# Roots by Newton steps, other banks and a later tap block in a transformer stack of three mixers, a convolution and a recurrence

**Profile.** How to read it: one execution, slowest core, us unless ns; L and a number is a source line. 1 busy time by engine, 2 the same in 40 slices (tenths; PEclk the granted TensorE clock), 3 DMA queues, 4 the chain that set the end, 5 groups by cost and what they waited for, 6 DMA issues and landing times.

```text
span 2068.2 us, 22984 instructions
## 1 busy us (share of the span) xinstructions
PE 1982.2 (96%) x9254; PEld 1563.3 (76%) x9254; DVE 1187.0 (57%) x1879; ACT 759.4 (37%) x1044; POOL 0.2 (0%) x4
## 2 busy tenths in 40 slices
PE   5899888999999999999999999999999999999997
PEld 4577677788888866577888888787877778888886
DVE  4236554766565468857665654466767856343444
ACT  4665544433232321244232323333344444232231
POOL 0000000000000000000000000000000000000000
PEclk9999889999999999999999999999999999999998
DMA  6112211254554233412545542211111122222211
GB/s 230 56 61 82 102 42 47 93 205 176 203 197 173 98 103 106 147 61 106 205 169 203 203 174 90 104 69 62 60 43 61 42 102 85 99 102 102 100 64 41
DMA packets 41249, 231.01 MB, mean 112 GB/s; under 512 B 6260, under 2 KB 7060, under 8 KB 15544
## 3 DMA queue, kind: packets, MB, share of 16 engines
q1 hardware_dynamic: 40760, 229.00, 30.5%
q10 hardware_dynamic: 384, 0.55, 0.1%
HBM read 218.74 MB, written 2.11 MB: 107 GB/s over the span
## 4 chain that ended last, share of the span: by engine, by line
PE 81%; DVE 4%; ACT 1%; issue 1%; DVEq 0%; ACTq 0%
PE ps L657 21%; PE ps L658 21%; PE ps L659 21%; PE ps L1140 2%; PE ps L705 2%; PE ps L1045 2%; PE ps L1173 1%; PE ps L694 1%; PE ps L691 1%; PE ps L690 1%; PE ps L1161 1%; DVE cy L2259 1%; PE ps L913 1%; PE ps L891 1%; PE ps L1103 1%
## 5 line engine op out<-in xcount | busy, mean ns | idle before, releaser
L657 PE MATMUL ps<-hh,wh 128*128 128x512 f32 x1370 | 559.2, 408 | 9.8 <-DVE wl L1830 2.9
L658 PE MATMUL ps<-hl,wh 128*128 128x512 f32 x1370 | 538.7, 393 | 0.0
L659 PE MATMUL ps<-hh,wl 128*128 128x512 f32 x1370 | 538.6, 393 | 0.0
L1830 DVE TENSOR_TENSOR wl<-raw,wh 128x2048 fp32r<-128x2048 f32 (+2 forms) x186 | 340.6, 1834 | 159.8 <-ACT wh L139 159.7
L139 ACT ACTIVATE wh<-raw 128x2048 fp32r<-128x2048 f32 (+2 forms) x166 | 282.7, 1706 | 334.4 <-PE ps L659 258.0
L657 PEld LDWEIGHTS ps<-hh,wh 128*128 128x128 f32 x1370 | 260.7, 190 | 81.2 <-issue 24.8
L659 PEld LDWEIGHTS ps<-hh,wl 128*128 128x128 f32 x1370 | 260.0, 190 | 56.0
L658 PEld LDWEIGHTS ps<-hl,wh 128*128 128x128 f32 x1370 | 260.9, 190 | 52.0 <-issue 3.1
L1904 DVE SCALAR_TENSOR_TENSOR xT<-ps,mod,xT 128x512 f32<-128x512 f32 x80 | 59.7, 749 | 161.1 <-PE ps L659 155.9
L657 PE MATMUL ps<-ffnHh,wh 128*128 128x512 f32 x256 | 99.6, 389 | 0.0
L658 PE MATMUL ps<-ffnHl,wh 128*128 128x512 f32 x256 | 99.6, 389 | 0.0
(11 more groups left out here) (377 smaller groups left out, 2653.0 us busy)
## 6 DMA issues: line engine op xcount, KB each, us to landing
raw<-in_m SPq DMA_DIRECT2D x64, 1024.0 KB, 4.9
raw<-in_ada SPq DMA_DIRECT2D x48, 1024.0 KB, 4.7
raw<-in_ffn SPq DMA_DIRECT2D x32, 1024.0 KB, 6.9
raw<-in_hin SPq DMA_DIRECT2D x20, 1024.0 KB, 4.8
raw<-in_win SPq DMA_DIRECT2D x10, 1024.0 KB, 6.9
raw<-in_cin SPq DMA_DIRECT2D x8, 1024.0 KB, 5.1
cus<-cu SPq DMA_DIRECT2D x112, 66.0 KB, 2.0
xT<-in_xT SPq DMA_DIRECT2D x16, 256.0 KB, 4.5
```

What stands on the lines that cost most here:

```text
L657: pe.e.matmul(out, wh[:, k, c], xh(k), start=i == 0, stop=False)
L658: pe.e.matmul(out, wh[:, k, c], xl(k), start=False, stop=False)
L659: t = pe.e.matmul(out, wl[:, k, c], xh(k), start=False, stop=i == n - 1)
L1830: t = dve.e.tensor_tensor(P.WL[p % NSPLIT][:, k, :], P.raw[n % NRAW][:, k, :], P.WH[p % NSPLIT][:, k, :].bitcast(F32), ALU.subtract)
```

**Timings so far.**

| what | value |
|---|---|
| time, median of 3 runs | 2067.98 us (2061.73 to 2071.97) |
| profiled execution: its own time | 2069.99 us |
| its span | 2068.2 us, mean granted clock 0.983 |
| TensorE busy | 1982.2 us, 96% |
| VectorE, ScalarE busy | 1187.0 us (57%), 759.4 us (37%) |
| last attention jobs, 245 to 350 us: TensorE busy, clock | 90.75 us of 105, 0.87 |
| output projection of the mixers, 350 to 395 us | 39.74 us of 45, 0.89 |
| start of the convolution, 735 to 770 us | 32.05 us of 35, 0.90 |
| its middle, 770 to 855 us | 83.15 us of 85, 0.98 |
| its end, 855 to 900 us | 45.00 us of 45, 1.00 |

**Task.**

```python
def first_block(...):
    h = rms_norm(x, norm1_w)
    cols = split_cols(h @ w_in, IN_SIZES)
    y_a = short_conv_mixer(...)          # group 0
    y_b = nsa_mixer(...)                 # group 1
    y_c = mla_mixer(...)                 # group 2
    y_d = stick_breaking_mixer(...)      # group 3
    y = concatenate([y_a, y_b, y_c, y_d]).reshape(B, S, N_GROUPS, GROUP_WIDTH)
    y = rms_norm(y, out_norm_w).reshape(B, S, D)
    x = x + y @ w_out
    x = x + square(relu(rms_norm(x, norm2_w) @ ffn_w1)) @ ffn_w2

def conformer_conv(h, w_in, dw_w, dw_b, ln_g, ln_b, w_out):
    a, gate = split(h @ w_in, 2)
    u = a * sigmoid(gate)
    y = depthwise_conv(u, dw_w, width=31) + dw_b
    y = silu(layer_norm(y, ln_g, ln_b))
    return y @ w_out
```

**Patch.** In the mixers, the two roots of the norms that go through ScalarE's Ln and Exp now take both functions from one table and add a Newton step on VectorE; their steps are spread over the attention turns 32 to 41 instead of standing in a stretch of their own; the NSA jobs run from the last rows to the first; output blocks 6 and 7 are finished as whole projections ahead of blocks 0 to 5, and some results go to other banks. In the convolution there are three buffers instead of two for the gated input, its shifted copies and the tap weights; TensorE's taps of a block come one block later; the root of the layer norm is taken on 128 columns with a seed and a Newton step; the low part of a weight slab is made inside the tap loop; the output projection starts with four blocks at once. One run of filler is taken out and one shortened from 20 matmuls to 3.

```diff
-TABLES = {ACT.Exp: "exp_and_others", ACT.Ln: "natural_log",
+TABLES = {ACT.Exp: "natural_log_exp_and_others", ACT.Ln: "natural_log",
...
-CO_TURNS = {46: 0, 48: 1, 54: 2, 62: 3}
+CO_TURNS = {40: 3, 46: 2, 54: 1, 62: 0}
...
     J = behind(jobs(0, 64), *((22 + 4 * i, ("gsq", 2, i)) for i in range(4)))
+    J[32].insert(0, ("brs", 0))
+    J = behind(J, (33, ("yrt",)), (33, ("kcn",)), (33, ("kct",)), (34, ("yrs",)), (34, ("ysc", 1)), (35, ("bre",)), (35, ("csoft",)), (35, ("gt", 4)),
+               (36, ("yhl",)), (36, ("brs", 1)), (36, ("gte", 4)), (36, ("gt", 5)), (37, ("gte", 5)), (37, ("ysc", 2)), (37, ("cl",)),
+               (38, ("cexp",)), (38, ("gt", 6)), (39, ("cw",)), (39, ("gte", 6)), (39, ("gt", 7)), (40, ("cT",)), (40, ("gte", 7)),
+               (41, ("cTe",)))
     out = [x for turns in zip(chunk(0, 8), chunk(1, 8)) for t in turns for x in t]
     out += [x for t in chunk(2) for x in t]
     out += interleave((prep, 23), (one, 36))
-    out += interleave((J[:16], 16), (two, 12))
+    out += J[0] + J[1] + two[0] + two[1] + interleave((J[2:16], 14), (two[2:], 8))
     out += [("zeros",), ("bl", 0), ("bl", 1)]
-    out += interleave((J[16:35], 19), (three, 34))
-    alone = [[("brs",)], [], [("bre",)], [("kct",)], [], [("csoft",)], [("cl",), ("gt", 4)], [("gte", 4), ("cexp",), ("gt", 5)],
-             [("cw",), ("gte", 5)], [("cT",), ("gt", 6)], [("cTe",), ("gte", 6)], [("gt", 7)], [("gte", 7)]]
-    out += interleave((J[35:48], 13), (alone, 13))
+    out += interleave((J[16:32], 16), (three, 26))
+    out += [x for t in J[32:38] for x in t]
     passes = [[("wo", c, q)] for c in range(8) for q in range(6)]
-    passes = behind(passes, *((6 * c + 6, ("wor", c)) for c in range(7)))
-    early, late = passes[:-9], passes[-9:]
-    out += interleave((J[48:], 19), (early, len(early)))
-    out += [("grs",)] + [x for t in late[:5] for x in t] + [("gt", 2), ("gt", 3), ("gte", 2), ("gte", 3)]
-    return out + [x for t in late[5:] for x in t] + [("wor", 7)]
+    passes = behind(passes, *((6 * c + 6, ("wor", c)) for c in range(6)))
+    early, late = passes[:-12], passes[-12:]
+    out += interleave((J[38:], 29), (early, len(early)))
+    out += [("grs",)] + [x for t in late[:8] for x in t] + [("gt", 2), ("gt", 3), ("gte", 2), ("gte", 3)]
+    return out + [x for t in late[8:] for x in t]
...
-        self.i = r // 4 if k < 32 else r // 8
+        self.i = r // 4 if k < 32 else 3 - r // 8
...
+def pe_first_two(pe, P, name, slabs, keys, banks):
+
+
+    Z, PS = P.Z, P.PS
+    ps = [P.split_pos[P.index[slab]] for slab in slabs]
+    out = []
+    for x, key in enumerate(keys):
+        b, before = P.banks.claim_mm(key) if x < 2 else P.banks.claim(key, banks[x - 2])
+        pe.wait_ge(Z.evac[b], before)
+        out.append((PS[b][:, :], P.WH[ps[x // 2] % NSPLIT], P.WL[ps[x // 2] % NSPLIT], slice(128 * (x % 2), 128 * (x % 2) + 128)))
+    for k in range(KC):
+        high, low = P.hh[:, k, :], P.hl[:, k, :]
+        pe.wait_ge(Z.hh, HH[name] + k + 1)
+        for x, (o, wh, wl, c) in enumerate(out):
+            pe.wait_ge(Z.wlo, ps[x // 2] + 1)
+            pe.e.matmul(o, wh[:, k, c], high, start=k == 0, stop=False)
+            pe.e.matmul(o, wl[:, k, c], high, start=False, stop=False)
+        pe.wait_ge(Z.hl, HL[name] + k + 1)
+        for x, (o, wh, wl, c) in enumerate(out[0:2]):
+            t = pe.e.matmul(o, wh[:, k, c], low, start=False, stop=k == KC - 1)
+            if k == KC - 1:
+                t.then_inc(Z.full[P.banks.bank(keys[x])], 1)
+    for x in (2, 3):
+        o, wh, wl, c = out[x]
+        for k in range(KC):
+            t = pe.e.matmul(o, wh[:, k, c], P.hl[:, k, :], start=False, stop=k == KC - 1)
+        t.then_inc(Z.full[P.banks.bank(keys[x])], 1)
+    for x in range(2):
+        P.spent[ps[x]] = P.banks.full(keys[2 * x + 1])
...
 def pe_out(pe, P, name, need):
-    for c in range(8):
-        if c == 0:
-            pe_first(pe, P, name, (name, 0), [(name, m) for m in range(2)])
-        elif c > 1:
-
-            pe_whole(pe, P, (name, c), (name, c // 2), c % 2, need, bank={2: 2, 3: 7}.get(c))
+    pe_first_two(pe, P, name, [(name, 0), (name, 1)], [(name, c) for c in range(4)], (2, 5))
+    for c in range(4, 8):
+        pe_whole(pe, P, (name, c), (name, c // 2), c % 2, need)
...
     pe_first(pe, P, "conv", ("cin", 0), [("ca", 0), ("cb", 0)])
     def taps(j):
-        i = j % 2
-        b, before = banks.claim(("tap", j), 4 + i)
+        i = j % 3
+        b, before = banks.claim(("tap", j), 4 + j % 2)
         pe.wait_ge(Z.evac[b], before)
-        pe.wait_ge(Z.u4[i], 256 * (j // 2 + 1))
+        pe.wait_ge(Z.u4[i], 256 * (j // 3 + 1))
         pe.wait_ge(Z.dg, j + 1)
         n = GROUPS[j]
         for q in range(n):
@@ -1046,23 +1106,28 @@
                        stop=q == n - 1)
         t.then_inc(Z.full[b], 1)
 
-    for j in range(KC):
-        if j < 7:
-            pe_whole(pe, P, ("ca", j + 1), ("cin", j + 1), 0, normed(P, "conv"), bank=2 if j == 0 else None)
-            if j == 1:
-                taps(0)
-            if j == 6:
-                total("mean", 2, P.acc[:, :], (Z.ysum, 5), True, True)
-            pe_whole(pe, P, ("cb", j + 1), ("cin", j + 1), 1, normed(P, "conv"), bank=3 if j == 0 else None)
-        if j == 7:
-            pe_idle(pe, P, "copies", 7, 12)
-            total("dev", 6, C.y[:, 6, :], (Z.yc, 7), True, False)
+    for j in range(7):
+        pe_whole(pe, P, ("ca", j + 1), ("cin", j + 1), 0, normed(P, "conv"), bank=2 if j == 0 else None)
+        if j == 6:
+            total("mean", 2, P.acc[:, :], (Z.ysum, 4), True, True)
+        pe_whole(pe, P, ("cb", j + 1), ("cin", j + 1), 1, normed(P, "conv"), bank=3 if j == 0 else None)
         if j:
-            taps(j)
-    total("var", 3, P.acc[:, :], (Z.vs, 6), True, False)
+            taps(j - 1)
+    taps(6)
+    taps(7)
+    total("dev", 6, C.two[:, :], (Z.two, 1), True, False)
+    fold("devf", 7, C.two, (Z.two, 1), True, False)
+    fold("var", 4, P.acc, (Z.vs, 6), True, False)
+    fold("devf", 7, C.y[:, 7, :], banks.evac(("tap", 7)), False, True)
+    fold("var", 4, C.sq[2], (Z.var_sq, 8), False, True)
     total("dev", 6, C.y[:, 7, :], banks.evac(("tap", 7)), False, True)
-    total("var", 3, C.sq[2][:, :], (Z.var_sq, 8), False, True)
-    pe_idle(pe, P, "variance", 7, 20)
+    b, before = banks.claim("vroot", 3)
+    pe.wait_ge(Z.evac[b], before)
+    pe.wait_ge(Z.vroot, 1)
+    for g in range(4):
+        t = mm(PS[b][:, 128 * g:128 * g + 128], wide(P.pick[:, g:g + 1], [0, 128]), P.fold[2], start=True, stop=True)
+    t.then_inc(Z.full[b], 1)
+    pe_idle(pe, P, "variance", 5, 3)
     pe_out(pe, P, "cout", normed(P, "cout"))
...
+    def group_root(g):
+
+        k = slice(4 * g, 4 * g + 4)
+        seed, two = M.sc[:, 2, k], P.R[:, 384 + 4 * g:388 + 4 * g]
+        dve.did(stt(two, M.sc[:, 0, k], 256 * EPS, seed, ALU.add, ALU.mult))
+        dve.settle()
+        dve.did(stt(two, two, -0.5 / 256, seed, ALU.mult, ALU.mult))
+        dve.settle()
+        dve.did(stt(seed, two, 1.5, seed, ALU.add, ALU.mult))
...
+    def add_taps(j):
+        b, y = banks.bank(("tap", j)), C.y[:, j, :]
+        dve.wait_ge(*banks.full(("tap", j)))
+        dve.settle()
+        tt(y, y, PS[b][:, :], ALU.add).then_inc(Z.evac[b], 1)
+        dve.wait_ge(*banks.evac(("tap", j)))
...
-        i, y, first = j % 2, C.y[:, j, :], 4 * GROUPS[j]
+        u, y, first = C.u[j % 3], C.y[:, j, :], 4 * GROUPS[j]
         dve.wait_ge(*banks.evac(("ca", j)))
-        dve.did(ts(y, C.u[i][:, first:first + S], V(P, "dww", j * 31 + first), V(P, "dwb", j), ALU.mult, ALU.add))
+        dve.did(ts(y, u[:, first:first + S], V(P, "dww", j * 31 + first), V(P, "dwb", j), ALU.mult, ALU.add))
         for k in range(first + 1, 31):
             dve.settle()
-            dve.did(stt(y, C.u[i][:, k:k + S], V(P, "dww", j * 31 + k), y, ALU.mult, ALU.add))
+            dve.did(stt(y, u[:, k:k + S], V(P, "dww", j * 31 + k), y, ALU.mult, ALU.add))
+            if k == 25 and j > 1:
+                add_taps(j - 2)
+                if j > 2:
+                    if j > 3:
+                        dve.wait_ge(Z.ysum, j - 3)
+                    else:
+                        dve.wait_ge(*banks.full(("row", "conv")))
+                    tt(P.acc[:, :], C.y[:, 0, :] if j == 3 else P.acc[:, :], C.y[:, j - 2, :], ALU.add).then_inc(Z.ysum, 1)
+            if k == 25:
+                stationary(j + 1)
+            if k == (22 if j == 0 else 28) and j < 6:
+                dve_slab(dve, P, ("cin", j + 1))
+        if j == 6:
+            dve.wait_ge(*banks.evac("mean"))
+            for x in range(5):
+                tt(C.y[:, x, :], C.y[:, x, :], C.mu[:, :], ALU.subtract).then_inc(Z.yc, 1)
         gate(j + 1)
-        stationary(j + 1)
-        dve.settle()
-        if j < 6:
-            dve.wait_ge(*banks.full(("tap", j)))
-            tt(y, y, PS[banks.bank(("tap", j))][:, :], ALU.add).then_inc(Z.evac[banks.bank(("tap", j))], 1)
```

(228 more changed lines are left out.)

72 lines of the change are left out of this document (43 added, 29 removed).

**After the run.** Run time went down by 1.5%.

The kernel takes 2037.03 us (2035.44 to 2039.07, 4 runs) against 2065.07 us before (2061.73 to 2071.97, 4 runs): ratio 0.9854, 95% interval 0.9836 to 0.9873. The forecast was 2042 us.

A forecast was written before the change was run, and what follows sets the result against it. The prediction took TensorE, busy 96% of the span, to bound the kernel. Convolution end 7 + 6, convolution start 3 and mixers 10 gave 26 us off 2068, so 2042 us, range 2026 to 2057.

The forecast's parts named there:

- Convolution end: End of the convolution: 7 of 7.94 us filler ahead of the last taps and 6 of 12.90 us ahead of output projection go.
- The forecast's way to a slower kernel: Removed filler returns as equal waits, the clock falls, thinner turns cost about 0.5 us each: about 2082 us; slower 0.04.
- Four blocks at once: Convolution's output projection: four output blocks share each arriving row, keeping TensorE supplied at VectorE's pace; no separate size.
- Convolution start: Start of the convolution: TensorE's one 2.9 us wait for the weights' low part goes; 3 us counted with low clock.
- the low clock around it: Convolution start: granted clock of 0.90 around the wait for the weights' low part, included in the 3 us counted.
- Mixers: Mixers, 245 to 350 us: roots beside large attention jobs and table loads off the last root's chain give 10 us.
- three waits of 13.9 us: Mixers, 245 to 350 us: 5.9 us for scaled rows, 4.2 and 3.8 us in attention; 10 counted with low clock.
- the two attention waits: Mixers, 245 to 350 us: TensorE waits 4.2 and 3.8 us in attention, part of the 13.9 us.
- The 5.9 us: Mixers, 245 to 350 us: TensorE's wait for scaled rows ahead of transposes, part of the 13.9 us.
- thinner turns make TensorE wait: Mixers: 36 projection passes over 29 turns instead of 39 over 19 may run short, about 0.5 us in each turn.

**Why the prediction was right, and where its reasons were not.**

**The main cause.** The kernel went from 2065.07 to 2037.03 us, ratio 0.9854. Two things carry it. The convolution's edits alone gave ratio 0.9901 (2045.63 against 2067.22 us), about 20 us; in the traces its stage went from 209.4 to 185.9 us, of which 2.7 us can be the execution alone (with the bank number alone changed, the untouched convolution took 206.8 us). One bank number in the mixers alone gave 0.9969 (2060.67 against 2067.22 us), about 6 us. Their product, 0.9870, is within the interval of the whole (0.9836 to 0.9873). With that bank number taken out of the whole change the ratio was 0.9892, as with the convolution alone: the rest of the mixers' new schedule is worth at most a few microseconds.

**The sum.** The forecast counted 16 us for the convolution and 10 us for the mixers. By the times it was about 20 us and, from the rest of the 28 us between the medians, about 8 us. That the total comes within 5 us is in part luck: one part was counted low and the other high, and the mixers' gain came from a place that was not looked at.

**Convolution end: right.** The forecast counted 7 us of 7.94 us filler ahead of the last taps and 6 us of 12.90 us ahead of the projection. Between the end of the last gate projection and the last taps the time fell by 13.2 - 10.4 = 2.8 us while a block of taps of 4.4 us was added, so 7.3 us went. From the end of the last taps to the start of the projection's first matmul (897.4; 862.4 us) it fell from 15.3 to 7.1 us, 8.2 us, and the projection itself grew by 0.7. The forecast's way to a slower kernel, that removed filler comes back as waits, is real: with the filler alone cut from the old kernel 18.9 us of it went, and the gain was 4.1 us, with waits of 3.2 and 4.3 us and slower taps in its place. The change gained more because it also shortened what the filler covered, as the traces have it; no run takes the two means apart. The taps of the block before now stand ahead of the last taps while their copies land. The root passes through 128 columns with one table load of 1.28 us in parallel with VectorE, where two loads of 1.28 us stood in its chain.

**Four blocks at once: of little weight.** The forecast gave it as what keeps TensorE supplied. With two blocks at once and the rest of the change kept the ratio was 0.9855, no different, and the stage 188.0 us instead of 185.9.

**Convolution start: right in kind, too small.** The forecast took one wait of 2.9 us for the weights' low part and counted 3 us with the low clock around it. Without the taps, the time up to the last gate projection fell by 8.8 us: 128.0 - 6 x 4.43 before, 114.7 - 5 x 4.43 after. TensorE's waits in it fell by 4.0 us (4.8 to 0.8), its busy time without the taps by the other 4.8. So two things were missing from the sum. One is a second wait, 1.9 us for the gate, of which 0.8 us is left. The other is the clock, which the forecast named and gave almost nothing. TensorE's matmuls around the first wait, before:

```profile
761.22 0.76 PE L657 MATMUL ps<-hh,wh 128*128 128x512 f32 x1 [2.94 <-DVE wl L1830]
761.77 0.63 PE L658 MATMUL ps<-hl,wh 128*128 128x512 f32 x1
762.20 0.63 PE L659 MATMUL ps<-hh,wl 128*128 128x512 f32 x1
...
767.44 0.39 PE L657 MATMUL ps<-hh,wh 128*128 128x512 f32 x1
767.67 0.39 PE L658 MATMUL ps<-hl,wh 128*128 128x512 f32 x1
```

After the wait matmuls start 0.43 us apart, then 0.23 again from 767.4 us. Twelve gaps at 0.43 cost 12 x 0.2 = 2.4 us, nearly as much as the wait. From 757 to 771 us the granted clock is 0.76. The Trainium skill, page "TensorE: Matmul & The Clock Gate", section "Part 1: The HAM clock gate (the "warmup" mystery)", says that the array runs at one of two clocks, 1.2 or 2.4 GHz, and that idleness brings the lower one; the spacings of 0.43 and 0.23 us are those two levels. But the same wait does not always cost that. In the run with the bank number alone changed, where the convolution is the old one, it looks like this:

```profile
753.61 0.47 PE L657 MATMUL ps<-hh,wh 128*128 128x512 f32 x1 [2.98 <-DVE wl L1830]
753.91 0.39 PE L658 MATMUL ps<-hl,wh 128*128 128x512 f32 x1
754.14 0.40 PE L659 MATMUL ps<-hh,wl 128*128 128x512 f32 x1
```

There matmuls start 0.23 us apart at once, at a granted clock of 1.00 from 742 to 762 us. Against that profile the start fell by 6.1 us and not by 8.8. With the low part put back behind the taps, and the rest of the change kept, the wait returned as 3.6 us, again without slow matmuls, and cost this start 3.0 us: what the forecast counted for it. The stage took 194.4 us, 8.5 us more, since the wait for the last shifted copies grew as well, by 3.8 us, and the taps behind it by 1.8.

**Mixers: about the right sum, from the wrong place.** The forecast counted 10 us from 245 to 350 us, out of three waits of 13.9 us, because the roots would run beside large jobs. The stage did end earlier, by 11.5 us in these two profiles and by 6 to 14 in other pairs of them, but most of the gain lies at 96 us. There the transposes of the fifth projection waited 7.5 us for bank 7, into which a norm's sums had been written; the bank was free only when VectorE had applied the root. In bank 2 there is no wait. With that number alone changed, the row sum behind the mixers came at 367.5 us instead of 375.0, 377.1 and 377.5 us in three runs with the old mixers; with the whole change and the old bank number the wait was back and the row sum came at 373.9 us. Of the places that the forecast did name, the two attention waits (4.2 and 3.8 us) went. The 5.9 us that it read as waits for scaled rows ahead of transposes are named by the row as waits for a low part (hl), whose making frees the bank into which the next transposes go; they are still 5.5 us. The wait for rows of the last root was another, 3.2 us, and it went: before, two table loads of 1.28 us stood in that root's chain, at 345.5 and 347.1 us, and now one follows the root. ScalarE at the last root, after:

```profile
333.77 0.30 ACT L141 ACTIVATE msc<-msc,few 128x4 f32<-128x4 f32 x1
334.10 0.20 ACT L141 ACTIVATE msc<-msc 128x4 f32<-128x4 f32 x1
334.32 1.28 ACT L137 ACT_TABLE_LOAD   x1
```

The Trainium skill, page "ScalarE: Activation LUTs", section "Table sets: the hidden batching unit", says that one set holds both the exponential and the logarithm; the two functions here stand 0.33 us apart with no load between. But TensorE's waits there were 22.2 us in all from 245 to 395 us before and are 20.6 us from 240 to 370 us after: a wait of 5.8 us ahead of the row sum (1.8 before) and one of 3.6 us for a tile that VectorE makes (`mkh`) nearly make up for those that went. What the forecast feared, that thinner turns make TensorE wait, did happen, in other turns: from 150 to 240 us TensorE was idle 2.8 us before (90 - 87.20) and 7.8 us after (90 - 82.20). The step that failed is the choice of the window: it looked at where the change had moved most steps and passed over the longest wait that TensorE has in the mixers behind their first norm, which one number of the diff removes.

**What is not settled.** How the rest of the mixers' schedule divides into its gain and loss was not taken apart, since together they are within the intervals. In the convolution, the third buffer, the later taps and the new root were only tried together. Why waits of nearly the same length (2.9, 3.0 and 3.6 us) are followed by the lower clock in one execution and not in another is open.

**What to carry to other kernels.**

Look at the matmuls behind a wait of TensorE before pricing it, and in more than one execution: a wait of 2.9 us cost some 5.3 here, and one of 3.0 us in the same code cost no more than itself. Look also at the far end of the stage: the place of one VectorE instruction was worth 3.0 us where TensorE waited for it and 5.5 us behind the last gate projection. Before cutting filler, find what ends at the same moment: cut alone it gave back 4 of 19 us, cut together with the chain that it covered about 15. When a long diff is read, follow the list of longest waits to its lines, bank numbers among them, and not the number of lines that moved.

**What was not expected.**

- The same instructions with nearly the same waits take different times up to the FFN. Three runs with the whole mixers' change have the row sum's filler at 363.6, 366.0 and 369.0 us. Between the first and the last, TensorE's busy time from 20 us to that mark is 307.30 and 314.16 us, at granted clocks of 0.97 and 0.95, with the same count of 1593 matmuls, while it is idle for 36.3 and 34.9 us: what differs is how much of the work falls at the lower clock. So a difference of 2 us in this stage between single profiles is no evidence. The new convolution is steadier: from the mark ahead of it to the end of its last gate projection it took 114.7 us in four runs.
- Putting the low part back behind the taps lengthened a wait at the other end of the stage, for the last block's copies, from 1.7 to 5.5 us. The cause stays open.
